# A decoder layer on eight cores: the opening's modulation as columns, filler matmuls, another order of loads, two decay matmuls a tile, moved modulation halves and staggered early up tiles

## The chip, the cores and the metric

The kernel runs on the eight cores of one Trainium2 chip, the same program on each. Its time is the device time of the slowest core in microseconds. Five engines of a core work side by side, each through its own list of instructions in order, and wait for one another by semaphores: TensorE (PE in the profile, its weight loads PEld), VectorE (DVE), ScalarE (ACT), GpSimd (POOL) and SyncE (SP), which issues all loads here.

## What is computed

One layer of a hybrid decoder on 2048 tokens of 1024 values, in f32. A vector `c` gives six modulation vectors by one product with a 1024x6144 matrix. Sub-layer 1 is a modulated RMSNorm, one projection into a state-space mixer (with a causal convolution, a decay per head and a scan over chunks of 128 tokens) and a gated group, and an output projection. Sub-layer 2 is a modulated RMSNorm and a gated MLP of width 2816 with a causal width-3 convolution. A final RMSNorm follows.

```python
mod = (silu(c) @ ada_w + ada_b)                      # sh1, sc1, g1, sh2, sc2, g2
h = rmsnorm(x, norm1_g) * (1 + sc1) + sh1
x = x + g1 * hybrid_mixer(h, ...)                    # decays: exp of sums of dt * a within and after a chunk
h = rmsnorm(x, norm2_g) * (1 + sc2) + sh2
gate, val = split(h @ w_up); x = x + g2 * ((silu(conv3(gate)) * val) @ w_down)
return rmsnorm(x, final_g)
```

## The kernel before, in words

Each core owns 256 tokens (plus a short border) and computes the state of all tokens ahead of them itself: it passes over eight tiles, r = 0 to 7, of which the first seven are earlier tokens (masked where there are none) and the last its own. Values lie with channels on the partitions and tokens along the row. Every product of two full-precision operands is three passes of fp32r matmuls over a high and a low part (`three`, L1494): high by high, low by high, high by low. ScalarE makes the high parts by a copy (`high_w`, `high_h`, `high_a`), VectorE or GpSimd the low ones by a subtraction (`low_w`, `split_h`, `low_a`).

The opening. The first two modulation vectors, sh1 and sc1, are needed before any projection. Their 8 MB of weights come as eight chunks, `ada_raw[:, c]`, one for each group of 128 channels. Half of a chunk's eight slices are weighted and added on VectorE (`chunk_sum`, L970), the other half go through TensorE (`row_first`, L1579): `c_act` is the stationary operand of one column, the weights stream past as 256 columns, and a last matmul adds VectorE's sum. ScalarE copies the resulting row out of PSUM (`mod_row_of`, L597), and `columns_first` (L1591) turns it into two columns by matmuls of one row. VectorE then makes shift and gain of the chunk (`first_mods`, `first_gain`), scales x (`scale_first_x`), ScalarE makes h (`first_h`), VectorE its low part (`low_first_h`), GpSimd masks the border (`mask_first_h`, L511), and `products_first` (L1609) multiplies this chunk with the weights of the first two output tiles. So chunk c's column work stands behind its own row work and behind the products of chunk c-2 in TensorE's list (L1764 to L1772). The order of loads on SP (L416 to L426) is: the vectors, weights unit 0, chunk 0, x of tile 0, small constants, chunks 1 to 7, unit 1, x of tile 1.

The tiles. Each tile has ten outputs q (two of B, eight of x), each 24 matmuls into one of three banks. ScalarE and VectorE apply the convolution (`tap`, `conv`), ScalarE the SiLU, TensorE transposes, VectorE weights the tokens, and `add_state` (L1657) adds to the state. Small work is placed between by hand: VectorE's chain for dt and the norm's inverse root stands in the gaps of the convolution (`beside`, L943). `decay` (L1648) makes the two rows of decay exponents of a tile from five f32 matmuls: sums of `da` within a chunk (`strict`), of the later chunk, and of `later`, the running sum of all tiles already passed (which lie later in the sequence). ScalarE takes the exponential, and `weight_tokens` (L1081) multiplies it with dt and adds this tile's two chunks to `later` in two linked steps. `cumulative` (L1665) does the own tile's sums in seven matmuls. The other four modulation vectors are summed by VectorE in halves (`ada_half`, L1010), each 1024 columns wide, after the outputs that `ADA_WHEN` (L115) lists for a tile, default (4, 5, 6, 7, 8, 8). `dt_product` (L1540) at the head of the next tile waits until VectorE has read the norm's sum out of bank 7 (`stat_read`, L1544).

The MLP. The 22 up tiles j take two banks each in turn of three pairs, so tile j waits for the product of tile j-3 (L1879). The first three tiles are computed before the second norm is known and are put right afterwards (`early_up`, L1206). For every j ScalarE does a tap (L800) and a SiLU (L805), VectorE two convolution steps (L1461, L1463), the product (L1466) and a low part (L1444); a unit's weights are split in between (`high_s`, `low_s`). Before, the loop does this for j = 0, 1, 2, ... strictly one after the other.

Of the kernel before, what the change touches and what calls it, by code (L numbers as in the profile page):

```python
# [21 lines left out]
P = 128  # L22
D, SEQ = 1024, 2048
KD = D // P
# [90 lines left out]
ADA_WHEN = {0: (8, 9), 1: (5, 6, 7, 8), 4: (8, 8, 9, 9)}  # L115
# [21 lines left out]
def build_program():  # L137
# [18 lines left out]
    with ctx:  # L156
# [23 lines left out]
        later = new("later_da", [P, NH])  # L180
# [33 lines left out]
        mod_row = at_("mod_row", [P, 2, 2 * P], F32, xd_at)  # L214
# [56 lines left out]
        b_row = [bank[3 + c][0:1, 0:2 * P] for c in range(2)]  # L271
        b_col = [bank[n][:, 472:474] for n in (5, 2)]
# [4 lines left out]
        def sem(name):  # L277
# [6 lines left out]
        row_mm, row_ok, mod0_mm, mod0_ok = sem("row_mm"), sem("row_ok"), sem("mod0_mm"), sem("mod0_ok")  # L284
# [14 lines left out]
            "dt_mm", "dt_abs", "dt_exp", "da_ok", "dec_mm", "dec_exp", "wgt_ok"))  # L299
        st_done, state_ok = sem("st_done"), sem("state_ok")  # L300
# [99 lines left out]
        def _(sp):  # L400
# [15 lines left out]
            load(0)  # L416
            first_chunk(0)
            sp.dma_start(x_raw[0][:, :, 0:PW], x_pre_d[0]).then_inc(x_in[0], 16)
            sp.dma_start(rows[:].rearrange("p c h -> p (c h)"),
# [3 lines left out]
            for c in range(1, N_ADA):  # L423
                first_chunk(c)
            load(1)
# [115 lines left out]
        def _(act):  # L541
# [55 lines left out]
            def mod_row_of(c):  # L597

                act.wait_ge(row_mm, c + 1)
                if c >= 2:  # L600
                    act.wait_ge(mod0_mm, c - 1)
                A.activation(mod_row[0:1, c % 2, :], b_row[c % 2], ACT.Copy).then_inc(row_ok, 1)

# [68 lines left out]
            high_w(0)  # L672
            mod_row_of(0)
# [4 lines left out]
            for c in range(1, N_ADA):  # L678
                mod_row_of(c)
                first_h(c - 1)  # L680
# [108 lines left out]
            high_s(S_UP + 4)  # L789
            high_s(S_UP + 5)  # L790
            for j in range(KF):
# [10 lines left out]
                if j >= UP_EARLY - 1:  # L802
                    high_s(S_UP + 4 + j)
                act.wait_ge(fconv_ok, j + 1)
                A.activation(xT[:, j % 4, 0:OT], acc[:, j % 4, 0:OT], ACT.Silu).then_inc(fsilu_ok, 1)  # L805
                if j:
                    high_a(j - 1)
# [12 lines left out]
        def _(dve):  # L820
# [189 lines left out]
            def ada_half(n2):  # L1010

                i, half = n2 // 2, n2 % 2
                n, k = ADA_UNIT[i], i % KD
                dve.wait_ge(*raw_full(n))
                part = adasum[:, half * D:(half + 1) * D]
                new_rows = raw[:, n % RAW, half * D:(half + 1) * D]
                if k == 0:
                    dve.wait_ge(*((mod_mm, 1) if i else (row_mm, N_ADA)))
# [62 lines left out]
            def weight_tokens(r):  # L1081
# [4 lines left out]
                link(V.tensor_tensor(later[:], later[:], da[:, 0, :], ALU.add))  # L1086
                link(V.tensor_tensor(later[:], later[:], da[:, 1, :], ALU.add))
# [176 lines left out]
            for k in range(ADA0_SUMMED):  # L1264
                low_w(0, k)
                chunk_sum(0, k)
            for n in range(3):
                x_rstd(0, n)
            chunk_sum(1, 0)
            x_rstd(0, 3)  # L1270
            chunk_sum(1, 1)
            first_mods(0)
            x_rstd(0, 4)
            chunk_sum(1, 2)
            first_gain(0)
            x_rstd(0, 5)
            chunk_sum(1, 3)
            x_rstd(0, 6)
            dt_weights()
            x_rstd(0, 7)  # L1280
            x_rstd(0, 8)
            scale_first_x(0)
            for c in range(2, N_ADA):
                chunk_sum(c, 0)
                low_first_h(c - 2)
# [5 lines left out]
                scale_first_x(c - 1)  # L1291
            low_first_h(KD - 2)
# [159 lines left out]
            for j in range(KF):  # L1452
                if j < UP_EARLY:
                    g, v = up_early(j)
                else:
                    g, v = (bank[n][:, 0:OT] for n in UP_BANKS[j % 3])
                a = acc[:, j % 4, :]
                dve.wait_ge(ftap_ok, j + 1)
                if j < UP_EARLY:
# [4 lines left out]
                                       op0=ALU.mult, op1=ALU.add).then_inc(fconv_ok, 1)  # L1464
                dve.wait_ge(fsilu_ok, j + 1)
                V.tensor_tensor(a[:, 0:OT], xT[:, j % 4, 0:OT], v, ALU.mult).then_inc(up_ok, 1)  # L1466
                if j == UP_EARLY - 1:
                    for early in range(j):
                        low_a(early)
                    low_s(S_UP + 6)  # L1470
                elif j >= UP_EARLY:
                    low_a(j - 1)
                    low_s(S_UP + 4 + j)
# [17 lines left out]
        def _(pe):  # L1491
# [87 lines left out]
            def row_first(c):  # L1579

                unit, n = ada_raw[:, c], 2 * P * c
                pe.wait_ge(ada_in[c], 16)
                pe.wait_ge(cact_ok, 1)
                if c >= 2:
                    pe.wait_ge(row_ok, c - 1)
                for k in range(ADA0_SUMMED, KD):
                    T.matmul(b_row[c % 2], c_act[:, k:k + 1], unit[:, k, :], start=k == ADA0_SUMMED, stop=False)  # L1587
                pe.wait_ge(ada0_ok, ADA0_SUMMED * (c + 1))
                T.matmul(b_row[c % 2], ones[:, 0:1], adasum[:, n:n + 2 * P], start=False, stop=True).then_inc(row_mm, 1)

            def columns_first(c):  # L1591

                pe.wait_ge(row_ok, c + 1)
                if c >= 2:
                    pe.wait_ge(mod0_ok, 2 * (c - 2) + 1)
                for n in range(2):
                    ins = T.matmul(b_col[c % 2][:, n:n + 1], mod_row[0:1, c % 2, n * P:(n + 1) * P], ones[0:1, 0:1],
                                   start=True, stop=True)
# [66 lines left out]
            def cumulative():  # L1665
                pe.wait_ge(da_ok, R + 1)
                pe.wait_ge(mod_ok, 3)
                for c, (_, t) in enumerate(CHUNKS):
                    ins = T.matmul(b_sum[0:t, c, :], tri[0:t, 0:t], da[0:t, c, :], start=True, stop=True)
                for c in range(2):  # L1670
                    T.matmul(b_sum[:, 3 + c, :], strict[:], da[:, c, :], start=True, stop=True)
                    ins = T.matmul(b_sum[:, 5 + c, :], ones[:], da[:, c, :], start=True, stop=True)
# [89 lines left out]

            pe.wait_ge(const_ok, 9)
            for c in range(N_ADA):  # L1764
                row_first(c)
                if c >= 2:
                    products_first(c - 2)
                columns_first(c)
                if c == 0:
                    stat_first()  # L1770
            products_first(KD - 2)
            products_first(KD - 1)  # L1772
# [215 lines left out]
```

## Time and profile before

| | |
|---|---|
| median of 3 runs | 776.04 us (775.61 to 777.24) |
| the profiled execution | 776.36 us, span of its slowest core 775.0 us (cores 770.3 to 775.0) |
| PE busy | 727.7 us, 94% of the span |
| DVE, ACT, POOL busy | 551.6 us (71%), 398.6 us (51%), 215.6 us (28%) |
| chain that ended last | PE 68%, DVE 17%, issue 8%, ACT 3%, DMA 1% |

All times below count from the start of the span. The slices of the page (19.4 us each) show PE at 3, 8, 9, 8 and 7 tenths in the first five and at 9 or more in nearly all others. Stages by the trace: the opening to 64 us, tile 0 to 103, tiles 1 to 6 to 349, the own tile and the mixer to 510, the output projection to 567, the up and down projections to 763, the last norm and the output to the end.

### The profile page before, as it was taken

What the parts mean: (1) busy time and instruction counts of PE and PEld (TensorE: products, weight loads), DVE (VectorE), ACT (ScalarE), POOL (GpSimd) and SP (SyncE); (2) the same over time, 40 slices, a digit from 0 to 9 for tenths busy, and PEclk for the clock granted to TensorE, in tenths of its full rate; (3) what the DMA queues carried; (4) which work ended last, traced back from release to release, by engine and by line L of the source; (5) the groups of instructions that cost most, each with busy time, mean ns of one, the idle gap of its engine ahead of it and who ended that gap; (6) DMA issues with size and microseconds to landing.
All of it is one profiled execution on the core that took longest, in us unless ns stands there. A gap on an engine that the chain in (4) does not pass through costs nothing.

```text
span 775.0 us, 16245 instructions; the slowest of 8 cores (770.3 to 775.0 us)
## 1 busy us (share of the span) xinstructions
PE 727.7 (94%) x5449; PEld 673.8 (87%) x5449; DVE 551.6 (71%) x1125; ACT 398.6 (51%) x621; POOL 215.6 (28%) x217
## 2 busy tenths in 40 slices
PE   3898799999999999999999999999999899999994
PEld 1458699998999989899879889989999899999993
DVE  2557977888787688887657875798887876665443
ACT  3237738382938375654473623445545645545430
POOL 0023545342535244415233665740000000000000
PEclk9898899999999999999999999989999999999998
DMA  8955051504050413134131155434643664535511
GB/s 238 343 192 164 2 164 46 174 21 145 3 164 1 165 55 118 47 98 134 44 109 55 55 159 148 147 146 164 220 162 109 216 219 165 175 123 186 181 45 55
DMA packets 22656, 99.98 MB, mean 129 GB/s; under 512 B 1968, under 2 KB 10416, under 8 KB 13232
## 3 DMA queue, kind: packets, MB, share of 16 engines
q1 hardware_dynamic: 22576, 98.95, 38.9%
q8 instruction: 46, 0.75, 0.4%
q14 instruction: 34, 0.28, 0.1%
HBM read 97.89 MB, written 1.06 MB: 128 GB/s over the span
## 4 chain that ended last, share of the span: by engine, by line
PE 68%; DVE 17%; issue 8%; ACT 3%; DMA 1%; DVEq 1%; ACTq 0%; SPq 0%; POOL 0%; POOLq 0%
PE banks L1498 47%; DVE acc L1044 3%; PE banks L1661 3%; PE bank L1498 3%; DVE adasum L1022 3%; PE banks L1587 2%; PE bank L1549 2%; PE banks L1635 2%; DMA ada_raw<-ada_first 1%; DVE w_lo L1030 1%; PE banks L1719 1%; DVE z_sb L1388 1%; DVE wx_lo L1030 1%; PE banks L1696 1%; PE bank L1575 1%
## 5 line engine op out<-in xcount | busy, mean ns | idle before, releaser
L1498 PE MATMUL banks<-h_hi,wx_hi 128*128 128x260 f32 (+1 forms) x640 | 195.5, 305 | 3.2 <-DVE wx_lo L1030 2.0
L1498 PE MATMUL banks<-h_lo,wx_hi 128*128 128x260 f32 (+1 forms) x640 | 184.4, 288 | 0.0
L1498 PE MATMUL banks<-h_hi,wx_lo 128*128 128x260 f32 (+1 forms) x640 | 184.4, 288 | 0.0
L1044 DVE SCALAR_TENSOR_TENSOR acc<-banks,vecs_sb,acc 128x256 f32<-128x256 f32 (+1 forms) x246 | 117.6, 478 | 60.4 <-ACT acc L624 49.5
L1498 PE MATMUL banks<-h_hi,w_hi 128*128 128x258 f32 (+1 forms) x512 | 151.9, 297 | 2.7 <-DVE acc L1466 2.7
L1498 PE MATMUL banks<-h_hi,w_lo 128*128 128x258 f32 (+1 forms) x512 | 147.4, 288 | 0.0
L1498 PE MATMUL banks<-h_lo,w_hi 128*128 128x258 f32 (+1 forms) x512 | 147.4, 288 | 0.0
L1498 PEld LDWEIGHTS banks<-h_hi,wx_hi 128*128 128x128 f32 x640 | 123.6, 193 | 7.6 <-issue 7.0
L1498 PEld LDWEIGHTS banks<-h_lo,wx_hi 128*128 128x128 f32 x640 | 124.2, 194 | 2.3 <-issue 2.1
L1498 PEld LDWEIGHTS banks<-h_hi,wx_lo 128*128 128x128 f32 x640 | 123.8, 194 | 0.0
L560 ACT ACTIVATE w_hi<-raw 128x2048 fp32r<-128x2048 f32 (+1 forms) x59 | 103.8, 1763 | 32.5 <-PE banks L1498 22.1
L508 POOL TENSOR_TENSOR w_lo<-raw,w_hi 128x512 fp32r<-128x512 f32 x60 | 86.9, 1478 | 93.4 <-ACT w_hi L560 93.4
L1498 PEld LDWEIGHTS banks<-h_hi,w_hi 128*128 128x128 f32 x512 | 99.3, 194 | 5.5 <-issue 5.1
L1030 DVE TENSOR_TENSOR w_lo<-raw,w_hi 128x2048 fp32r<-128x2048 f32 (+1 forms) x44 | 89.7, 2044 | 16.9 <-ACT w_hi L560 16.7
L1498 PEld LDWEIGHTS banks<-h_lo,w_hi 128*128 128x128 f32 x512 | 99.8, 195 | 1.5 <-issue 1.4
L1498 PEld LDWEIGHTS banks<-h_hi,w_lo 128*128 128x128 f32 x512 | 99.6, 195 | 0.0
L624 ACT ACTIVATE acc<-banks,vecs_sb 128x256 f32<-128x256 f32 (+1 forms) x82 | 45.5, 556 | 74.6 <-PE banks L1498 74.4
L538 POOL TENSOR_TENSOR x<-x,rst 128x258 f32<-128x258 f32 x2 | 1.5, 779 | 253.0 <-DVE x L1488 253.0
L485 POOL TENSOR_TENSOR x_raw<-x_raw,rst 128x520 f32<-128x520 f32 (+1 forms) x28 | 33.0, 1212 | 92.7 <-DVE rst L844 92.7
L494 POOL TENSOR_TENSOR h_lo<-x_raw,h_hi 128x260 fp32r<-128x260 f32 (+1 forms) x56 | 42.9, 770 | 44.4 <-ACT x_raw L589 44.0
L476 POOL TENSOR_TENSOR x_sq<-x_sq 128x520 f32<-128x520 f32 (+3 forms) x28 | 38.1, 1372 | 17.5 <-ACT x_sq L577 15.5
L635 ACT ACTIVATE xT<-acc 128x256 f32<-128x256 f32 (+1 forms) x78 | 32.4, 415 | 20.2 <-DVE acc L1044 19.8
(317 smaller groups left out, 1496.1 us busy)
## 6 DMA issues: line engine op xcount, KB each, us to landing
raw<-units SPq DMA_DIRECT2D x64, 1024.0 KB, 5.9
raw<-units SPq DMA_DIRECT2D x16, 704.0 KB, 4.0
ada_raw<-ada_first SPq DMA_DIRECT2D x8, 1024.0 KB, 19.7
x_raw<-x_pre SPq DMA_DIRECT2D x7, 1040.0 KB, 5.6
x_raw<-x_own SPq DMA_DIRECT2D x1, 1048.0 KB, 4.7
x<-x_own SPq DMA_DIRECT2D x1, 1032.0 KB, 12.3
out<-x SPq DMA_DIRECT2D x4, 258.0 KB, 2.8
wsT<-ws_t SPq DMA_DIRECT2D x1, 512.0 KB, 4.5
```

Of the source, the lines that this page charges most:

```text
L476: G.tensor_tensor(x_sq[:, to:to + count, 0:w], x_sq[:, to:to + count, 0:w], x_sq[:, to + half:to + half + count, 0:w], ALU.add).then_inc(s ...
L485: G.tensor_tensor(x, x, rst[:, 0:w].unsqueeze(1).broadcast_to([P, KD // XN_PARTS, w]), ALU.mult).then_inc(xn_ok, 1)
L494: G.tensor_tensor(lo[:, k, 0:w], x_raw[r % 2][:, k, 0:w], hi[:, k, 0:w].bitcast(F32), ALU.subtract).then_inc(hlo_ok, 1)
L508: ins = G.tensor_tensor(lo[:, part], raw[:, n % RAW, part], hi[:, part].bitcast(F32), ALU.subtract)
L560: A.activation(hi[:, 0:size], raw[:, n % RAW, 0:size], ACT.Copy).then_inc(w_hi_ok, 1)
L624: A.activation(acc[:, q % 4, 0:t], bank[q % 3][:, HALO:HALO + t], ACT.Identity, bias=vec("cb", j), scale=vec("cw", 36 + j)).then_inc(tap_o ...
L635: A.activation(dst, acc[:, q % 4, 0:t], ACT.Silu).then_inc(silu_ok, 1)
L1022: V.scalar_tensor_tensor(out=part, in0=new_rows, scalar=c_act[:, k:k + 1], in1=part, op0=ALU.mult, op1=ALU.add).then_inc(ada_ok, 1)
L1030: ins = V.tensor_tensor(lo[:, c], raw[:, n % RAW, c], hi[:, c].bitcast(F32), ALU.subtract)
L1044: ins = V.scalar_tensor_tensor(out=a[:, 0:t], in0=bank[q % 3][:, lo:lo + t], scalar=vec("cw", 12 * (2 - back) + j), in1=a[:, 0:t], op0=ALU ...
L1498: ins = T.matmul(out, w, a, start=first and n == 0, stop=last and n == 2)
L1661: ins = T.matmul(pair[:, g, :], btok[:, r % 2, c, g * P:(g + 1) * P], xdec[:, g, c, :], start=r == 0 and c == 0, stop=r == R - 1 and c == 1)
```

## The change

- Opening: `row_first` and `mod_row_of` go. `columns_first` takes the 128x128 blocks of the chunk as stationary operands and `c_act`'s column as the moving one: eight matmuls of one column, and two more that add VectorE's sum; the result lies in PSUM as columns at once. The columns stand in banks 3, 4 and 5, 6.
- Seven f32 matmuls of 512 columns whose result nobody reads are added: five ahead of everything, two ahead of chunk 3.
- Order of loads: chunk 0, x of tile 0, chunk 1, the constants, chunk 2, unit 0, chunks 3 to 7, and on as before. ScalarE splits unit 0 after the constants, VectorE its quarters within chunks 3 to 5. TensorE's list runs columns three chunks ahead of the products.
- `decay`: two matmuls of 32 columns instead of five of 16. The sums over later tokens of both chunks are kept as two rows; a new step, `later_first`, makes one of them on VectorE in the gap after the third convolution step of output 3, and TensorE waits for it (`later_ok`); `weight_tokens` has one linked step less. `cumulative`: four matmuls instead of seven.
- `ADA_WHEN`: tiles 2 and 5 take (3, 4, 5, 6, 7, 8).
- Up tiles: taps 0 to 2 stand ahead of the loop, the convolution, SiLU and product of tiles 0 to 3 are interleaved, and the split of units 6 and 7 (`S_UP + 6`, `S_UP + 7`) stands between them. A SiLU of `c`, whose result is not used again, stands ahead of the taps.

```diff
-ADA_WHEN = {0: (8, 9), 1: (5, 6, 7, 8), 4: (8, 8, 9, 9)}
+ADA_WHEN = {0: (8, 9), 1: (5, 6, 7, 8), 2: (3, 4, 5, 6, 7, 8), 4: (8, 8, 9, 9), 5: (3, 4, 5, 6, 7, 8)}
...
-        b_row = [bank[3 + c][0:1, 0:2 * P] for c in range(2)]
-        b_col = [bank[n][:, 472:474] for n in (5, 2)]
+        b_col = [t[:, :, 472] for t in (trp, pair)]
...
-            load(0)
             first_chunk(0)
             sp.dma_start(x_raw[0][:, :, 0:PW], x_pre_d[0]).then_inc(x_in[0], 16)
+            first_chunk(1)
...
-            for c in range(1, N_ADA):
+            for c in range(2, N_ADA):
                 first_chunk(c)
+                if c == 2:
+                    load(0)
...
-            high_w(0)
-            mod_row_of(0)
             squares_first()
             act.wait_ge(const_in, 16 * 3)
             A.activation(rows[:, 1, :], rows[:, 1, :], ACT.Exp).then_inc(a_exp, 1)
             A.activation(wdt_parts[:, :, 0, :], wdt_raw[:], ACT.Copy).then_inc(wdt_h, 1)
-            for c in range(1, N_ADA):
-                mod_row_of(c)
-                first_h(c - 1)
+            high_w(0)
+            for k in range(KD - 1):
+                first_h(k)
             high_w1(0)
...
+            A.activation(c_act[:], vecs[:, AT["c"]:AT["c"] + KD], ACT.Silu)
+            for j in range(UP_EARLY):
+                up_tap(j)
+            high_s(S_UP + 6)
+            up_silu(0)
+            up_silu(1)
+            up_tap(3)
+            high_a(0)
+            up_silu(2)
+            high_a(1)
+            high_s(S_UP + 7)
+            up_silu(3)
+            high_a(2)
+            for j in range(UP_EARLY + 1, KF):
+                up_tap(j)
+                high_s(S_UP + 4 + j)
+                up_silu(j)
+                high_a(j - 1)
...
+            def later_first(r):
+
+                dve.wait_ge(da_ok, r + 1)
+                V.tensor_tensor(later[:, 0, :], later[:, 1, :], da[:, 1, :], ALU.add).then_inc(later_ok, 1)
...
+                if at == 11 and r < R:
+                    later_first(r)
...
-                link(V.tensor_tensor(later[:], later[:], da[:, 0, :], ALU.add))
-                link(V.tensor_tensor(later[:], later[:], da[:, 1, :], ALU.add))
+                link(V.tensor_tensor(later[:, 1, :], later[:, 0, :], da[:, 0, :], ALU.add))
...
             for k in range(ADA0_SUMMED):
-                low_w(0, k)
                 chunk_sum(0, k)
...
+            scale_first_x(0)
             dt_weights()
+            scale_first_x(1)
+            low_w(0, 0)
+            low_first_h(0)
+            for c in range(3, N_ADA):
                 chunk_sum(c, 0)
+                if c > 3:
+                    low_first_h(c - 2)
...
+                if c == 3:
+                    low_first_h(1)
+                if c < 6:
+                    low_w(0, c - 2)
...
+            up_conv(0)
+            up_conv(1)
+            up_product(0)
+            up_conv(2)
+            up_product(1)
+            low_s(S_UP + 6)
+            up_product(2)
+            low_a(0)
+            up_conv(3)
+            low_a(1)
+            up_product(3)
+            low_a(2)
+            low_s(S_UP + 7)
...
-            def row_first(c):
...
+            def columns_first(c):
+
+                unit, cols = ada_raw[:, c], 2 * P * c
                 pe.wait_ge(ada_in[c], 16)
                 pe.wait_ge(cact_ok, 1)
+                if c == 1:
+                    pe.wait_ge(stat_read, 1)
                 if c >= 2:
                     pe.wait_ge(mod0_ok, 2 * (c - 2) + 1)
                 for n in range(2):
+                    for k in range(ADA0_SUMMED, KD):
+                        T.matmul(b_col[c % 2][:, n:n + 1], unit[:, k, n * P:(n + 1) * P], c_act[:, k:k + 1],
+                                 start=k == ADA0_SUMMED, stop=False)
+                pe.wait_ge(ada0_ok, ADA0_SUMMED * (c + 1))
+                for n in range(2):
+                    ins = T.matmul(b_col[c % 2][:, n:n + 1], adasum[:, cols + n * P:cols + (n + 1) * P], ones[:, 0:1],
+                                   start=False, stop=True)
                 ins.then_inc(mod0_mm, 1)
...
                 pe.wait_ge(da_ok, r + 1)
-                T.matmul(b_sum[:, 4, :], strict[:], da[:, 1, :], start=True, stop=False)
-                T.matmul(b_sum[:, 4, :], ones[:], later[:], start=False, stop=True)
-                T.matmul(b_sum[:, 3, :], strict[:], da[:, 0, :], start=True, stop=False)
-                T.matmul(b_sum[:, 3, :], ones[:], da[:, 1, :], start=False, stop=False)
-                T.matmul(b_sum[:, 3, :], ones[:], later[:], start=False, stop=True).then_inc(dec_mm, 1)
+                T.matmul(b_sum[:, 3:5, :], strict[:], da[:, 0:2, :], start=True, stop=False)
+                pe.wait_ge(later_ok, r + 1)
+                T.matmul(b_sum[:, 3:5, :], ones[:], later[:], start=False, stop=True).then_inc(dec_mm, 1)
...
+                t, two = SHORT, da[:, 0:2, :]
+                T.matmul(b_sum[0:t, 2, :], tri[0:t, 0:t], da[0:t, 2, :], start=True, stop=True)
+                for at, sums in ((0, tri), (3, strict), (5, ones)):
+                    ins = T.matmul(b_sum[:, at:at + 2, :], sums[:], two, start=True, stop=True)
...
+            def warm(count):
+
+                for _ in range(count):
+                    T.matmul(bank[2][:, 0:512], ones[:], ones[:, 0:1].broadcast_to([P, 512]), start=True, stop=True)
+
+            pe.wait_ge(const_ok, 3)
+            warm(5)
             pe.wait_ge(const_ok, 9)
...
+            columns_first(0)
+            stat_first()
+            columns_first(1)
+            columns_first(2)
+            warm(2)
+            columns_first(3)
+            products_first(0)
+            columns_first(4)
+            products_first(1)
+            columns_first(5)
+            products_first(2)
+            products_first(3)
+            columns_first(6)
+            products_first(4)
+            columns_first(7)
+            products_first(5)
+            products_first(6)
+            products_first(7)
```

## Rows read from the trace of the kernel before

**Rows 1.** The page: chain that ended last, share of the span by engine

```profile
PE 68%; DVE 17%; issue 8%; ACT 3%; DMA 1%; DVEq 1%; ACTq 0%; SPq 0%; POOL 0%; POOLq 0%
```

**Rows 2.** Windows: PE, PEld, DVE, ACT, POOL busy, PEclk, DMA share, GB/s

```profile
2.00:12.00 10.00, 0.00 (x0) 0.00 (x0) 0.71 (x2) 3.40 (x3) 0.78 (x3) 1.00 0.95 265
12.00:24.00 12.00, 11.26 (x34) 6.29 (x35) 3.85 (x9) 4.17 (x8) 0.00 (x0) 1.00 0.91 286
24.00:38.50 14.50, 11.43 (x45) 4.64 (x42) 10.78 (x34) 2.47 (x6) 1.79 (x4) 0.76 1.01 349
35.00:57.00 22.00, 21.66 (x120) 12.19 (x118) 12.77 (x40) 6.72 (x18) 4.50 (x10) 1.00 0.66 230
59.00:65.00 6.00, 5.24 (x24) 4.67 (x23) 2.72 (x6) 4.56 (x8) 1.22 (x3) 0.50 0.35 89
```

**Rows 3.** Timeline of PE, opening: start, us, engine, line, instruction, [idle before]

```profile
12.13 3.57 PE L1587 MATMUL banks<-ada_raw,c_act 128*1 128x256 f32 x8 [12.13 <-DMA ada_raw<-ada_first]
17.16 0.98 PE L1597 MATMUL banks<-ones,mod_row 1*128 1x1 f32 x4 [0.61 <-ACT mod_row L602]
...
44.34 1.89 PE L1587 MATMUL banks<-ada_raw,c_act 128*1 128x256 f32 x8
...
48.01 0.60 PE L1597 MATMUL banks<-ones,mod_row 1*128 1x1 f32 x4
...
61.12 0.56 PE L1616 MATMUL bank<-h_hi,wdt 128*128 128x260 f32 x1 [0.77 <-POOL h_lo L517]
```

**Rows 4.** Timelines of ACT and DVE, opening

```profile
7.96 1.91 ACT L560 ACTIVATE wx_hi<-raw 128x2048 fp32r<-128x2048 f32 x1 [2.70 <-DMA raw<-units]
...
12.25 0.68 DVE L1030 TENSOR_TENSOR wx_lo<-raw,wx_hi 128x512 fp32r<-128x512 f32 x1
...
57.34 0.15 DVE L987 TENSOR_TENSOR mods<-banks,vecs_sb 128x2 f32<-128x2 f32 x1
```

**Rows 5.** Timeline of PE: matmuls of one column, own tile

```profile
359.47 1.84 PE L1575 MATMUL bank<-ones,adasum 128*128 128x1 f32 x16
```

**Rows 6.** Windows around small matmuls: columns as in rows 2

```profile
358.00:366.00 8.00, 8.00 (x72) 7.98 (x70) 6.75 (x15) 3.85 (x6) 5.00 (x4) 1.00 0.06 26
...
464.00:468.00 4.00, 4.00 (x50) 3.75 (x50) 4.00 (x5) 0.39 (x1) 4.00 (x3) 1.00 0.27 104
468.00:471.50 3.50, 3.50 (x19) 3.50 (x18) 2.65 (x2) 0.00 (x0) 2.61 (x2) 0.52 0.00 0
```

**Rows 7.** Timelines of POOL and PE, end of tile 0

```profile
85.08 4.70 POOL L485 TENSOR_TENSOR x_raw<-x_raw,rst 128x520 f32<-128x520 f32 x4 [15.16 <-DVE rst L844]
...
103.28 0.36 PE L1498 MATMUL banks<-h_hi,wx_hi 128*128 128x260 f32 x1 [0.28 <-issue]
```

**Rows 8.** Timelines of PE and DVE, decay of tile 2

```profile
164.84 0.29 PE L1651 MATMUL bank<-da,strict 128*128 128x16 f32 x2
...
165.88 0.37 PE L1498 MATMUL banks<-h_hi,wx_hi 128*128 128x260 f32 x1
...
164.28 0.47 DVE L1044 SCALAR_TENSOR_TENSOR acc<-banks,vecs_sb,acc 128x256 f32<-128x256 f32 x1
```

**Rows 9.** Waits of PE (total, times, longest); timeline of DVE, tile 2

```profile
PE bank L1549 <- DVE ms L873: 3.6, 3, 1.6
...
170.13 1.66 DVE L1044 SCALAR_TENSOR_TENSOR acc<-banks,vecs_sb,acc 128x256 f32<-128x256 f32 x3 [1.96 <-ACT acc L624]
...
182.75 2.47 DVE L1022 SCALAR_TENSOR_TENSOR adasum<-raw,c_act,adasum 128x1024 f32<-128x1024 f32 x2
```

**Rows 10.** Waits of PE, timelines, a window: early up tiles

```profile
PE banks L1498 <- DVE acc L1466: 2.7, 1, 2.7
...
591.67 1.28 ACT L805 ACT_TABLE_LOAD   x1 [6.53 <-DVE acc L1463]
...
603.56 0.42 DVE L1466 TENSOR_TENSOR acc<-xT,banks 128x258 f32<-128x258 f32 x1 [0.61 <-ACT xT L805]
...
604.50:608.00 3.50, 3.50 (x19) 3.50 (x19) 2.90 (x3) 1.92 (x3) 0.00 (x0) 0.52 0.58 234
```

More of the change, by code:

```diff
@@ L179, in build_program @@
                                                   ("dt_b", "dt_e", "dt_s", "dt_q", "dt_p", "dt_t", "da"))
-        later = new("later_da", [P, NH])
+        later = new("later_da", [P, 2, NH])
         sdec, wgt = new("sdec", [P, 2, NH]), new("wgt", [P, 2, NH])
@@ L213, in build_program @@
         xdec = at_("xdec", [P, 2, 2, GROUP_D], F32, xd_at)
-        mod_row = at_("mod_row", [P, 2, 2 * P], F32, xd_at)
         att = at_("att", [P, NH, P], F32, xd_at)
@@ L283, in build_program @@
         raw_in = [sem(f"raw_in{n}") for n in range(RAW)]
-        row_mm, row_ok, mod0_mm, mod0_ok = sem("row_mm"), sem("row_ok"), sem("mod0_mm"), sem("mod0_ok")
+        mod0_mm, mod0_ok = sem("mod0_mm"), sem("mod0_ok")
         sq0_ok, xs0_ok = sem("sq0_ok"), sem("xs0_ok")
@@ L299, in build_program @@
             "dt_mm", "dt_abs", "dt_exp", "da_ok", "dec_mm", "dec_exp", "wgt_ok"))
+        later_ok = sem("later_ok")
         st_done, state_ok = sem("st_done"), sem("state_ok")
@@ L595, in squares_first @@
                     A.activation(x_sq[:, k:k + 2, 0:PW], x_raw[0][:, k:k + 2, 0:PW], ACT.Square).then_inc(sq0_ok, 1)
[L597 to L602, printed above, removed]
             def first_h(k):
@@ L787, in high_a, with up_tap @@
                 A.activation(a_hi[:, j, :], acc[:, j % 4, 0:OT], ACT.Copy).then_inc(ahi_ok, 1)
-            high_s(S_UP + 4)
-            high_s(S_UP + 5)
-            for j in range(KF):
+            def up_tap(j):
                 if j < UP_EARLY:
@@ L801, in _, with up_silu @@
                              scale=vec("fw", 2 * KF + j)).then_inc(ftap_ok, 1)
-                if j >= UP_EARLY - 1:
-                    high_s(S_UP + 4 + j)
+            def up_silu(j):
                 act.wait_ge(fconv_ok, j + 1)
                 A.activation(xT[:, j % 4, 0:OT], acc[:, j % 4, 0:OT], ACT.Silu).then_inc(fsilu_ok, 1)
-                if j:
-                    high_a(j - 1)
+            high_s(S_UP + 4)
+            high_s(S_UP + 5)
+            A.activation(c_act[:], vecs[:, AT["c"]:AT["c"] + KD], ACT.Silu)
[16 more added lines that the diff above has]
+                high_a(j - 1)
             high_a(KF - 1)
@@ L1017, in ada_half @@
                 if k == 0:
-                    dve.wait_ge(*((mod_mm, 1) if i else (row_mm, N_ADA)))
+                    dve.wait_ge(*((mod_mm, 1) if i else (mod0_mm, N_ADA)))
                     V.tensor_scalar(part, new_rows, c_act[:, k:k + 1], None, ALU.mult).then_inc(ada_ok, 1)
@@ L1264, in _ @@
             for k in range(ADA0_SUMMED):
-                low_w(0, k)
                 chunk_sum(0, k)
-            for n in range(3):
+            first_mods(0)
+            first_gain(0)
+            for k in range(3):
+                chunk_sum(1, k)
+            x_rstd(0, 0)
+            chunk_sum(1, 3)
+            for n in range(1, 4):
                 x_rstd(0, n)
[L1269 to L1272, printed above, removed]
+            first_mods(1)
             x_rstd(0, 4)
-            chunk_sum(1, 2)
-            first_gain(0)
+            first_gain(1)
             x_rstd(0, 5)
-            chunk_sum(1, 3)
-            x_rstd(0, 6)
+            for k in range(3):
+                chunk_sum(2, k)
+                x_rstd(0, 6 + k)
+            chunk_sum(2, 3)
+            scale_first_x(0)
             dt_weights()
[L1280 to L1283, printed above, removed]
+            scale_first_x(1)
+            low_w(0, 0)
+            low_first_h(0)
+            for c in range(3, N_ADA):
                 chunk_sum(c, 0)
-                low_first_h(c - 2)
+                if c > 3:
+                    low_first_h(c - 2)
                 chunk_sum(c, 1)
@@ L1451, in _, with gate_and_value, up_conv @@
             low_s(S_UP + 5)
[L1452 to L1457, printed above, removed]
+            def gate_and_value(j):
+                return up_early(j) if j < UP_EARLY else (bank[n][:, 0:OT] for n in UP_BANKS[j % 3])
+            def up_conv(j):
+                (g, _), a = gate_and_value(j), acc[:, j % 4, :]
                 dve.wait_ge(ftap_ok, j + 1)
@@ L1464, in _, with up_product @@
                                        op0=ALU.mult, op1=ALU.add).then_inc(fconv_ok, 1)
+            def up_product(j):
+                _, v = gate_and_value(j)
                 dve.wait_ge(fsilu_ok, j + 1)
[L1466 to L1473, printed above, removed]
+                V.tensor_tensor(acc[:, j % 4, 0:OT], xT[:, j % 4, 0:OT], v, ALU.mult).then_inc(up_ok, 1)
+            up_conv(0)
[11 more added lines that the diff above has]
+            low_s(S_UP + 7)
+            for j in range(UP_EARLY + 1, KF):
+                up_conv(j)
+                up_product(j)
+                low_a(j - 1)
+                low_s(S_UP + 4 + j)
             low_a(KF - 1)
@@ L1577, in mod_columns @@
                     ins.then_inc(mod_mm, 1)
-            def row_first(c):
-                unit, n = ada_raw[:, c], 2 * P * c
+            def columns_first(c):
+                unit, cols = ada_raw[:, c], 2 * P * c
                 pe.wait_ge(ada_in[c], 16)
                 pe.wait_ge(cact_ok, 1)
[L1584 to L1593, printed above, removed]
+                if c == 1:
+                    pe.wait_ge(stat_read, 1)
                 if c >= 2:
@@ L1596, in columns_first @@
                 for n in range(2):
-                    ins = T.matmul(b_col[c % 2][:, n:n + 1], mod_row[0:1, c % 2, n * P:(n + 1) * P], ones[0:1, 0:1],
-                                   start=True, stop=True)
+                    for k in range(ADA0_SUMMED, KD):
[5 more added lines that the diff above has]
+                                   start=False, stop=True)
                 ins.then_inc(mod0_mm, 1)
@@ L1667, in cumulative @@
                 pe.wait_ge(mod_ok, 3)
[L1668 to L1672, printed above, removed]
+                t, two = SHORT, da[:, 0:2, :]
+                T.matmul(b_sum[0:t, 2, :], tri[0:t, 0:t], da[0:t, 2, :], start=True, stop=True)
+                for at, sums in ((0, tri), (3, strict), (5, ones)):
+                    ins = T.matmul(b_sum[:, at:at + 2, :], sums[:], two, start=True, stop=True)
                 ins.then_inc(csum_mm, 1)
@@ L1761, in spatial @@
                 ins.then_inc(tr_done, 1)
-            pe.wait_ge(const_ok, 9)
[L1764 to L1772, printed above, removed]
+            def warm(count):
[3 more added lines that the diff above has]
+            warm(5)
+            pe.wait_ge(const_ok, 9)
+            columns_first(0)
[16 more added lines that the diff above has]
+            products_first(7)
             for q in range(2, NCONV):
```

## The prediction, made before the change was run

> **What bounds the kernel now.** I read the chain of waits first: 68% of the span ends on PE [rows 1], so an edit counts where PE stands idle, where its list holds work that can go, or where it runs at the lower of its two clock levels. Next come PE's own idle gaps, found in its timeline. They are few: most lie ahead of 96 us; behind that, PE waits 3.6 us in three places for VectorE's reading of the norm [rows 9] and 2.7 us once in the up tiles [rows 10]. Third, the windows: in the opening PE is busy 21.66 of 22 us and VectorE only 12.77 [rows 2]. So the opening is bound by PE's list: one chunk takes 48.01 + 0.53 - 44.34 = 4.2 us, of which 1.9 is row work, 0.5 columns, and the rest the closing of the row and eight matmuls of products [rows 3]. One caution: the windows show a clock of 1.00 up to 24 us, but the rows at 12.13 and 17.16 take nearly twice what those at 44.34 and 48.01 take, so they ran at the lower level, 1.2 GHz.
>
> **Opening.** Chunk 7's products, the last, begin at 61.12 [rows 3]; all that follows hangs on them. I lay out the new order.
>
> Loads: the first 1 MB load is used at 7.96 [rows 4], the second arrives at about 12.1 [rows 3]. The bytes ahead of the end of chunk 7 are the same in both orders, 10.7 MB. The windows moved 2.65 MB by 12, 6.1 by 24, 11.1 by 38.5 [rows 2]. At 7.96 some 1.6 MB had moved and 1.2 were due, so a load lands when 0.4 MB more than its end has moved: chunk 3 (6.5 MB) at 26.5, chunk 7 at 38.5, one each 3.0 us.
>
> VectorE: 12.77 us busy over 22/4.2 = 5.2 chunks is 2.4 a chunk; with short waits I take 2.7, and 0.68 more [rows 4] in chunks 3 to 5 for the quarters of unit 0. The statistics, the root and both x scalings stand ahead of chunk 3; I let it begin there at 27.8 instead of 26.5 (an estimate). Then 27.8 + 3 x 3.4 + 2 x 2.7 = 43.4, and with the low part of chunk 6 the shift of chunk 7 is at 44.8.
>
> PE: a chunk's columns are ten f32 matmuls of one column, two instructions each. Sixteen such took 359.47 to 361.17, 0.106 each at the higher clock [rows 5], so 2.1 us; products 1.15. From about 28 (behind the two filler matmuls) five columns and five products end at 28 + 10.5 + 5.8 + 0.7 for waits = 45.0. So the shift of chunk 7 is at 45.1; PE and VectorE are nearly level. Before, from this shift (57.34 [rows 4]) to the last products (61.12) 3.8 us passed; the same chain stays. The last products begin at 48.9, **12.2 us earlier**. Best end: VectorE undelayed and PE hidden, 46, a gain of 15. Worst end: see the rivals.
>
> The order of the Trainium skill's page "TensorE: Matmul & The Clock Gate" (section "LDWEIGHTS (loading the stationary operand)") speaks on this price: a load costs its columns at 1.2 GHz, 107 ns for 128. By it the columns would cost 2.1 us at either clock level, and the first rival below would lose most of its price. The row at 17.16, at the lower level, has 0.98 us for four, 0.245 each [rows 3]; I go by the row.
>
> The five first filler matmuls lie in time in which PE had nothing (before 12.1), as far as they end by about 9; five f32 ones of 512 columns are twice as wide as those of 12.13, whose four took 3.57 us [rows 3], so 8.9 us at the lower level and less once it rises. ScalarE's row copies and the wait for them go. Later loads: units 1 to 3 still come by 51, and ScalarE's splits of units 2 and 3, at 65 and 69 before, move to 53 and 57: no new wait.
>
> **Tile 0.** Its end is POOL's: from 85.08, when the root of tile 1 is ready, POOL works without a gap until PE may start tile 1 at 103.28, and PE waits 0.28 for it [rows 7]. So `later_first`, which stands ahead of that root on VectorE, costs 0.2 here, and the linked step saved behind it brings nothing. **-0.2 us** (ends: -0.5 and +0.3).
>
> **Decay.** Five matmuls took 164.84 to 165.88, 1.04 us, 0.21 each [rows 8]; two remain: 0.62 saved in tiles 1 to 6, where PE hardly idles. Against it the new wait: the third convolution step of output 3 ends at 164.75 [rows 8], `later_first` at about 165.0, and the second matmul would like to start at 165.05. It is level, so up to 0.25 is lost; queued behind on PE are all outputs. I take 0.5 x 6 = **3.0 us** (ends 0 and 3.9). `cumulative` drops three matmuls: **0.6**.
>
> **Modulation halves.** In tile 2 VectorE runs two halves after output 8, 2.47 us, and PE waits for the norm's reading behind them; tile 5 is alike, and with a small one in tile 1 the three waits sum to 3.6, the longest 1.6 [rows 9]. One half, 1.2 us, moves to output 3. Its cover is VectorE's idle 1.96 us before output 5 [rows 9]; the convolution of output 4 gets later, for which PE has three banks. 2 x 1.2 = **2.4 us** (ends 0 and 3.1).
>
> **Up tiles.** PE runs out of banks because the product of tile 3 ends at 603.98, and waits 2.65 us, from 601.5 [rows 10]. Then the clock is at 0.52 for 3.5 us (19 matmuls instead of the usual 29 at 0.12), 1.5 us more by my count. New order: the table load of 1.28 us, at 591.67 before, where VectorE stood waiting [rows 10], lies ahead of tap 0 in ScalarE's idle 6.5 us. Going step by step with the old durations, tap 2 ends at 589.0, unit 6's high part at 590.9, SiLU 0 at 592.2, products 0, 1, 2 at 593.1, 594.6, 597.2, convolution 3 at 598.7, product 3 at 599.9, and unit 6's low part at 596.8, all ahead of 601.5. Unit 7 and product 4 (604.3) are ahead of PE's next need, 48 matmuls of 0.12 later, at 607.3. So the wait goes and the clock stays up: **4.2 us** (ends 0 and 4.2). Next late is nothing until the end; PE has no gap to 763 but this one.
>
> **Sum.** 12.2 - 0.2 + 3.0 + 0.6 + 2.4 + 4.2 = 22.2. The profiled execution took 776.36 us (span 775.0), 0.3 over the median; 776.36 - 22.2 = 754.2, against the median 753.9. I say 754.
>
> **Rivals.**
>
> 1. *The opening stays at the lower clock level.* A list of one-column matmuls may not hold the clock. For it: between 464 and 468 PE looks busy throughout, with 50 instructions, most of them small, and the clock is at 0.52 right after; for the other side, at 358 to 366 two groups of sixteen one-column matmuls stand among full ones and it stays at 1.00 [rows 6]. Neither stretch has as many as the new opening, two thirds of PE's time. Price: 0.23 each, 4.6 a chunk, products 24 in 5.24 us, 0.22 each, 1.75 [rows 2]. From 28.9: 5 x 4.6 + 5 x 1.75 = 31.8, columns of 7 done at 60.7, last products at 64.5 (62.5 at 0.21 each), 1.4 to 3.4 later than before instead of 12.2 earlier. Time 754 + 14.6 = 768.
> The Trainium skill's page "TensorE: Matmul & The Clock Gate" (section "Loop structure matters more than you think") says that a loop whose matmuls wait for a DMA between bursts runs cold; by that rule this rival is the outcome, 768. The trace agrees so far that the windows show 0.50 after waits [rows 2].
>
> 2. *Slower than before: the column matmuls cost as much as the old row matmuls at the lower level.* Place: chunks 3 to 7. Price: 3.57 us for eight instructions [rows 3], 0.43 each in the steady part, 8.6 a chunk: 28.9 + 5 x 8.6 + 7 x 2.2 = 87, last products 26 later, 754 + 12.2 + 26 = 792. It decides from the point where the opening loses the other 10 us, at 0.27 an instruction. Against it: 0.245 in the one row at that level [rows 3].
>
> 3. *The edits behind the opening do nothing.* The decay's wait eats what two matmuls save, and VectorE, not the place of one half, sets tiles 2 and 5: 754 + 5.4 = 760. For it: the level times in rows 8. Against it: the idle 1.96 in rows 9.
>
> **How the numbers follow.** Forecast 0.60, rival 1 0.21, rival 3 0.14, rival 2 0.05. The forecast's own range is 748 to 760, from its ends (opening +3, decay and halves +1.6, or -5 from these). To 8 in 10 it must reach to rival 1 up to its mean, so 748 to 768. A measurement of this kernel cannot tell 0.2% (1.6 us) from no change; forecast and rivals 1 and 3 are beyond it by far. Faster 0.93, same 0.02, slower 0.05.
>
> **What would show it.** Last products near 49, tile 1's first output near 91; PEclk at 1.00 from 28 to 48 (0.5 there means rival 1, and 20 instructions of 0.23); `decay` at 0.42 us with no idle ahead of its second matmul; no wait for L873's successor above 0.5 in tiles 2 and 5; no PE gap and no 0.5 in the up tiles. The prediction is wrong if the clock falls in the opening, or if a load or VectorE, not PE, makes chunk 7's columns later than 47.

## The result, and the profile after

The changed kernel takes 769.78 us (median of 8 runs), the kernel before 776.4 beside it. The ratio is 0.9911, 95% interval 0.9899 to 0.9924: faster by about 7 us (0.9%), where 22 were forecast, and outside the range of 748 to 768. What came is close to the first rival, the opening at the lower clock level, which said 768. In some runs the cores of one die show a lower granted clock and end some per cent later; all ratios here, and the medians of the experiments, leave such runs out.

The profiled execution took 771.04 us. The spans of its cores show more than their maximum does (spans and mean granted clock, kernel after):

```profile
core 0: 768.5 us, clock 0.957
...
core 2: 756.4 us, clock 0.970
...
core 6: 769.7 us, clock 0.951
core 7: 769.2 us, clock 0.955
```

One list of instructions ran on all eight cores, and one core was finished at 756.4, near the forecast. The time is that of the slowest, 13 us later. The windows over the opening tell the two apart (columns as in [rows 2], core 2 and then core 6; PEclk is the granted clock, 1.00 at the upper level of 2.4 GHz and 0.50 at the lower of 1.2):

```profile
core 2: us, PE busy (x) PEld busy (x) DVE busy (x) ACT busy (x) POOL busy (x), PEclk, DMA share, GB/s
24.00:45.00 21.00, 21.00 (x102) 18.93 (x101) 14.95 (x42) 5.34 (x12) 4.49 (x12) 0.58 1.00 339
24.00:65.00 41.00, 39.92 (x225) 36.82 (x224) 25.99 (x69) 17.40 (x27) 11.12 (x20) 0.70 0.73 252
...
core 6: us, PE busy (x) PEld busy (x) DVE busy (x) ACT busy (x) POOL busy (x), PEclk, DMA share, GB/s
24.00:45.00 21.00, 20.64 (x85) 18.52 (x85) 15.63 (x44) 6.26 (x11) 3.40 (x9) 0.50 1.00 340
24.00:65.00 41.00, 40.62 (x176) 38.20 (x176) 23.06 (x65) 10.90 (x19) 5.83 (x16) 0.50 0.62 217
```

PE is busy nearly without a break on both, at a granted clock of 0.50 on core 6, the lower of the two levels, from 24 to 65. On core 2 it comes back for some stretches. From 24 to 45 four of the eight cores (0, 3, 6, 7) are at 0.50 and four at 0.58. What that does to the products of the chunks shows in the line of their first weight load (duration in ns, then start of the first and of the last; core 2 and then core 6):

```profile
L1657 PEld LDWEIGHTS bank<-h_hi,wdt x8: 186/333/334, 30.1 to 55.7; 128*128 128x128 f32 x8
```

```profile
L1657 PEld LDWEIGHTS bank<-h_hi,wdt x8: 286/333/334, 35.4 to 65.2; 128*128 128x128 f32 x8
```

On core 6 in detail (timeline of PE, kernel after):

```profile
7.97 1.92 PE L1634 MATMUL banks<-c_act,ada_raw 128*128 128x1 f32 x16
...
27.76 3.76 PE L1804 MATMUL banks<-ones 128*128 128x512 f32 x4
31.31 3.41 PE L1634 MATMUL banks<-c_act,ada_raw 128*128 128x1 f32 x16
...
37.32 3.41 PE L1634 MATMUL banks<-c_act,ada_raw 128*128 128x1 f32 x16
...
43.32 3.41 PE L1634 MATMUL banks<-c_act,ada_raw 128*128 128x1 f32 x16
46.58 0.99 PE L1638 MATMUL banks<-ones,adasum 128*128 128x1 f32 x4
47.44 0.57 PE L1657 MATMUL bank<-h_hi,wdt 128*128 128x260 f32 x1
...
65.21 0.56 PE L1657 MATMUL bank<-h_hi,wdt 128*128 128x260 f32 x1 [0.22 <-POOL h_lo L518]
...
107.71 0.36 PE L1542 MATMUL banks<-h_hi,wx_hi 128*128 128x260 f32 x1 [0.88 <-POOL h_lo L500]
```

Sixteen one-column instructions (eight f32 matmuls of two each) took 1.92 us (0.12 each) at the upper level, and 3.41 (0.213 each) once the clock was at 0.50. The last products start at 65.21, against 61.12 before [rows 3]: the new opening made the slowest core 4.1 us later. Over all eight cores of the two profiles they start between 59.2 and 62.2 before, and between 55.8 and 66.4 after: 0.6 us later on the mean, 4.2 on the latest core. Yet the span is 5.3 us shorter (775.0 to 769.7), so the rest, behind the last products, gained 9.4. PE's waits after (us in total, times, longest) show them:

```profile
PE bank L1694 <- DVE later_da L957: 1.1, 3, 0.5
...
PE bank L1593 <- DVE ms L884: 1.0, 2, 0.5
```

The wait for the norm's reading is 1.0 us in all, 0.5 at most, instead of 3.6 and 1.6 [rows 9]. The wait for the early up tiles [rows 10] is not in the list any more, and the clock there is at 1.00 (windows):

```profile
596.00:604.00 8.00, 8.00 (x69) 8.00 (x69) 7.00 (x10) 5.87 (x8) 0.00 (x0) 1.00 0.60 201
```

New is the decay's wait for `later_da`, 1.1 us in three places, and at the end of tile 0 the 0.28 of [rows 7] has become 0.88 (the last row of PE's timeline above).

### The profile page after: what moved, and what is told of

It is laid out like the page before. It is cut to its first block, busy times and chain, and to the rows that moved or that the text cites. A ratio compares the mean times of both kernels' runs of the same rounds, so it can differ in the third digit from the quotient of the medians.

```text
span 769.7 us, 16247 instructions; the slowest of 8 cores (756.4 to 769.7 us)
## 1 busy us (share of the span) xinstructions
PE 735.3 (96%) x5463; PEld 692.3 (90%) x5463; DVE 555.1 (72%) x1125; ACT 396.6 (52%) x614; POOL 215.2 (28%) x217
## 4 chain that ended last, share of the span: by engine, by line
PE 74%; DVE 12%; issue 7%; ACT 3%; DMA 1%; POOL 1%; DVEq 1%; SPq 0%; ACTq 0%; POOLq 0%
PE banks L1542 54%; DVE acc L1062 3%; PE bank L1542 3%; PE banks L1634 2%; DVE adasum L1040 2%; PE banks L1700 2%; PE bank L1593 2%; PE banks L1676 1%; DMA x_raw<-x_pre 1%; PE banks L1757 1%; DVE z_sb L1414 1%; PE banks L1734 1%; PE banks L1647 1%; PE bank L1619 1%; PE banks L1638 1%
```

## The experiments

All are measured in rounds with the kernel before on the same chip, and the times stand beside that.

**Columns or waits?** The first run keeps every wait, load, weight and instruction of the opening, and widens only what the one-column matmuls stream: 96 times the same column, into an unused part of the same banks. The two matmuls that add VectorE's sum are widened alike (left out below).

```
- b_col = [t[:, :, 472] for t in (trp, pair)]
+ b_col = [t[:, :, 400:496] for t in (trp, pair)]
- T.matmul(b_col[c % 2][:, n:n + 1], unit[:, k, n * P:(n + 1) * P], c_act[:, k:k + 1],
+ T.matmul(b_col[c % 2][:, n, :], unit[:, k, n * P:(n + 1) * P],
+          c_act[:, k:k + 1].broadcast_to([P, 96]),
...
- V.tensor_tensor(both, b_col[c % 2], bias, ALU.add)
+ V.tensor_tensor(both, b_col[c % 2][:, :, 0], bias, ALU.add)
```

> The kernel after, with the moving operand of the opening's one-column matmuls made 96 columns wide (the same column 96 times over, in an unused part of the same banks; VectorE reads the first). Same number of instructions, same weights, same waits. Theory A, the granted clock is lost because TensorE's list in the opening is nearly all matmuls of one column: the clock of the stretch from 22 to 67 us returns to the upper level on the slow cores, a chunk's 32 instructions take about half of the 6.0 us that they take in the kernel after, the last products come near 49 to 50 us instead of 65.2, and the time falls to 754 to 757. Rival B, the clock is lost because TensorE waits for the chunks between its bursts: the waits are untouched, so the stretch stays at the lower level, the last products stay at 64 to 66 and the time at 768 to 771. Rival C, the opening is bound by the landing of the chunks and not by the clock: the clock may rise but the last products stay past 60.

Measured: 756.13 us beside 774.62, ratio 0.9762 (0.974 to 0.9785). The windows of cores 2 and 6 again:

```profile
core 2: us, PE busy (x) PEld busy (x) DVE busy (x) ACT busy (x) POOL busy (x), PEclk, DMA share, GB/s
24.00:45.00 21.00, 18.80 (x147) 17.03 (x147) 19.04 (x56) 7.24 (x13) 5.62 (x12) 1.00 0.99 336
...
core 6: us, PE busy (x) PEld busy (x) DVE busy (x) ACT busy (x) POOL busy (x), PEclk, DMA share, GB/s
24.00:45.00 21.00, 18.59 (x147) 17.11 (x146) 18.86 (x55) 5.83 (x14) 5.66 (x12) 1.00 1.00 338
24.00:65.00 41.00, 34.30 (x262) 31.29 (x261) 33.44 (x95) 20.49 (x33) 12.10 (x20) 1.00 0.80 270
```

PE now stands idle 2.4 of the 21 us on core 6, where it stood idle 0.36 in the kernel after, and runs at 1.00 where it ran at 0.50. More waiting, and the level held: what PE streams decides here, not its waits. Five cores are at 1.00 in this window; the other three are at 0.92, 0.92 and 0.86, and the one at 0.86 has no idle time in it. All eight cores end within 748.0 to 753.6, and their last products start between 48.2 and 51.4. The timeline of PE on core 6:

```profile
39.99 1.92 PE L1635 MATMUL banks<-c_act,ada_raw 128*128 128x96 f32 x16
41.75 0.61 PE L1640 MATMUL banks<-ones,adasum 128*128 128x96 f32 x4
...
43.17 1.92 PE L1635 MATMUL banks<-c_act,ada_raw 128*128 128x96 f32 x16
...
47.35 0.36 PE L1659 MATMUL bank<-h_hi,wdt 128*128 128x260 f32 x1 [0.79 <-POOL h_lo L519]
...
50.07 0.36 PE L1659 MATMUL bank<-h_hi,wdt 128*128 128x260 f32 x1 [1.53 <-POOL h_lo L519]
```

Sixteen instructions take 1.92 us, what sixteen of one column took at the upper level (7.97 above): the 95 further columns cost nothing. A chunk takes 3.2 us (39.99 to 43.17) and the last products start at 50.07. In this kernel the two waits for GpSimd, 0.79 and 1.53, are what is late next.

**The rest without the opening.** The kernel before with the decay, the halves and the staggered tiles of the change, and its own opening (loads, rows, VectorE's and ScalarE's order); as a difference from the kernel after:

```
- pe.wait_ge(const_ok, 3)
- warm(5)
...
- columns_first(6)
- products_first(4)
...
+ for c in range(N_ADA):
+     row_first(c)
...
```

> The kernel before with everything of the change but the opening: two decay matmuls a tile, the joined cumulative sums, modulation halves moved ahead, early up tiles staggered; load order, rows and products of the opening as before. If the terms of the prediction behind the opening hold (0.6 + 3.0 + 2.4 + 4.2 less 0.2, about 10), the time is 766.4 of 776.4; from the trace of the kernel after, which gained 9.4 from its last products on, 767. Then the new opening by itself costs about 3 us in the time of the slowest core. If those edits move nothing (the third rival of the prediction), 775 to 777.

Measured: 765.52 us beside 774.62, ratio 0.988 (0.9858 to 0.9903), so 9.3 us by the ratio (7.5 to 11.0), where the terms say 10.0. It is ahead of the whole change (0.9911), though the two intervals overlap a little: the new opening, as it stands, costs time instead of saving 12.2 us, 2.4 us by the ratios and 4.1 by the last products of the slowest core. With the level held it saves: from 765.52 to 756.13 is 9.4 us, on one chip.

**The warming matmuls.** Two runs leave all seven out, one the middle two, and one is the kernel after once more, for a comparison on one chip.

```
  pe.wait_ge(const_ok, 3)
- warm(5)
...
  columns_first(2)
- warm(2)
  columns_first(3)
```

The run without the middle two keeps the first five.

> The kernel after without its seven warming matmuls. Theory A (the level is lost to the one-column matmuls that follow, whatever came before): the slow cores fall to the lower level anyway, and the time is that of the kernel after within 2 us, 768 to 772. If the warming matmuls hold the upper level for a part of the chunks, the lower stretch starts earlier, the last products come later than 65.2 by up to 4 us, and the time is 771 to 775.

Measured: 765.88 us, ratio 0.9893 (0.9864 to 0.9921). Below both cases of the expectation. The level falls on every core without them too, as theory A said (0.50 to 0.51 from 24 to 45), but the time came out lower than with them, though the ratio alone does not tell it from 0.9911.

> The kernel after without the two warming matmuls between the chunks 2 and 3; the five at the start stay. In the kernel after those two took 3.76 us on the slowest core at the lower level, and the kernel without any of the seven came out at 766.2 against 769.8. Theory: the two are the loss, since the level falls in spite of them and they stand in TensorE's order ahead of chunk 3; time 765.5 to 767. Rival: the five at the start cost it, by bringing the level up early and so its fall early; time 769 to 771.

Measured: 767.16 us, ratio 0.9899 (0.9884 to 0.9914), just above the upper end of the theory's range and below that of its rival.

> The kernel after, unchanged, beside the next three on one chip. 769 to 771; it is here so that the price of the warming matmuls is read within one chip.

> The kernel after without its seven warming matmuls, a second time. If they cost time (the two in the middle took 3.76 us at the lower level), 1.5 to 4 us faster than the kernel after on this chip. If what the runs so far showed was the difference between chips, within 1 us of it.

Measured: 769.1 with the warming matmuls, ratio 0.9917 (0.99 to 0.9934), and 767.37 without, ratio 0.9897 (0.9878 to 0.9916). That is 1.7 us in favour of none, with intervals that overlap a little. No run shows a gain from the matmuls, though four cores reach 0.58 from 24 to 45 with them in the first profile, and none more than 0.53 in the two without. That they cost 1 to 2 us is likely: their row at 27.76 takes 3.76 us, and the last products of the latest core start at 66.4 in both profiles with all seven, at 63.0 and 63.8 in the two without, and at 64.0 with the first five. The times don't settle it.

**Wide columns without warming.**

> The 96-column operand of the first run and no warming matmuls. Theory A: the wide matmuls bring the level up by themselves, so the time is that of the first run within 2 us, 754 to 758. If the warming matmuls are what the level needs at the start, the chunks run at the lower level as in the kernel after, last products near 65, and the time is 766 to 771.

Measured: 755.28 us, ratio 0.9755 (0.9733 to 0.9777). The windows of core 6 (as in [rows 2]):

```profile
24.00:38.50 14.50, 11.37 (x72) 11.10 (x72) 11.92 (x35) 5.35 (x9) 3.38 (x8) 0.76 1.00 338
35.00:57.00 22.00, 20.31 (x157) 19.65 (x157) 14.77 (x39) 10.79 (x17) 5.34 (x12) 0.91 0.78 264
```

The level falls, 0.76 in the one window and 0.91 in the next, but it comes back by itself, and the time is that of the first run. So neither the warming matmuls nor an unbroken upper level is needed: with 96 columns the clock returned, where with one column it stayed at 0.50 from 24 to 65 on core 6.

**The terms behind the opening, one by one**, each alone in the kernel before.

```
e5: - five matmuls a tile (strict x2, ones x3)   + two of 32 columns, later_first ahead of them
e6: + ADA_WHEN: 2: (3, 4, 5, 6, 7, 8), 5: (3, 4, 5, 6, 7, 8)
e7: + up_tap, up_conv, up_product in the staggered order
```

> The kernel before with the decay edit alone: two matmuls a tile in place of five, the extra sum on VectorE ahead of them, cumulative sums joined. By the prediction's terms 3.0 and 0.6 less up to 0.25 a tile where TensorE waits for the new sum: faster by 2.4 to 3.6 us. If TensorE's five small matmuls were covered by the waits for VectorE around them, 0 to 1 us.

Measured: 772.38 beside 774.84 us, ratio 0.9962 (0.9948 to 0.9976), 2.9 us by the ratio.

> The kernel before with the modulation halves moved ahead into tiles 2 and 5 and nothing else. By the prediction's term faster by 2.4 us. If the halves only move the load of VectorE from one stage into another that is as full, within 0.5 us of before; if tiles 2 and 5 have no slack on VectorE, slower by up to 2.4 us.

Measured: 772.89 us, ratio 0.9971 (0.996 to 0.9982), 2.2 us by the ratio.

> The kernel before with the early up tiles staggered and nothing else. By the prediction's terms faster by 4.2 us, of which 2.65 is the wait and 1.5 the level of the clock after it. If only the wait goes and the clock falls anyway, 2.7; if the stagger only moves the wait behind the early tiles, 0 to 1.

Measured: 771.15 us, ratio 0.9948 (0.9934 to 0.9962), 4.0 us by the ratio (2.9 to 5.1, so more than the wait of 2.65 alone). In PE's waits of this last one the norm's reading stands as before, and the wait for the up tiles of [rows 10] is gone; what is left of waits for `acc` is another (the line of the convolution in front):

```profile
PE bank L1586 <- DVE ms L892: 3.7, 3, 1.6
...
PE banks L1535 <- DVE acc L1063: 1.0, 1, 1.0
```

The three sum to 9.1, and together they gave 9.3 (7.5 to 11.0): there is no sign that a gain is counted twice.

**The wide opening once more, and its next wait.**

> The 96-column operand without warming matmuls, a second time: 9 to 11 us faster than the kernel of the second run here, 0.974 to 0.977 of before.

Measured: 756.28 us beside 775.37, ratio 0.9754 (0.9732 to 0.9776), 11.1 us below the one-column kernel without warming on the same chip (767.37); spans of the cores 749.9 to 755.7.

```
- products_first(4)
- columns_first(7)
+ columns_first(7)
+ products_first(4)
```

> As the run before it, with the columns of the last chunk ahead of the products of the fifth in TensorE's order. In the trace with the 96-column operand TensorE waits 0.8 and 1.5 us for GpSimd ahead of the last two products, at the end of a chain that begins with the columns of the last chunk. If that chain starts earlier, the last products come up to 0.9 us sooner and the time is lower by 0.5 to 0.9. If VectorE's sums of the last chunk set the chain instead, the same within 0.3 or slower by up to 0.5, as the products wait behind the columns.

Measured: 755.64 us, ratio 0.9746 (0.9728 to 0.9764). Against 0.9754 that is 0.08%, within what these runs can tell: no gain is shown. The trace of its slowest core shows what held chunk 7 (timelines of PE and VectorE, from two views):

```profile
46.49 0.61 PE L1640 MATMUL banks<-ones,adasum 128*128 128x96 f32 x4
...
47.66 0.43 DVE L1026 TENSOR_TENSOR h_lo<-x_raw,h_hi 128x260 fp32r<-128x260 f32 x1 [1.11 <-ACT x_raw L604]
48.01 0.15 DVE L1006 TENSOR_TENSOR mods<-banks,vecs_sb 128x2 f32<-128x2 f32 x1
```

The columns were done at 47.1, and VectorE's last sum of the chunk at 46.15, but VectorE took the columns only at 48.01, behind the low part of chunk 6, for which it had waited 1.11 us on ScalarE. So in this profile neither the place of the columns nor VectorE's sums is the limit, but the step of chunk 6 that stands ahead in VectorE's list; no run moves that step.

The version with 96 columns beats both kernels in four measurements, by 2.4 to 2.5% against before, 1.5 to 1.7 percentage points more than the change as made.

## Why the prediction was wrong, step by step

- **What failed is the opening's term, in its step that a chunk's columns take "0.106 each at the higher clock", so 2.1 us.** The count of 20 instructions held; the level did not. At the lower level a chunk's columns took 4.2 us (43.32 to 46.58 + 0.99; counted like the 0.106, from 43.32 to the next row at 46.58, 0.204 each) and a whole chunk 6.0 (37.32 to 43.32) where 2.1 + 1.15 were worked out, and +12.2 became -4.1. With the level held (96 columns) the same list gave the last products at 50.07 instead of the 48.9 worked out, 11.1 us earlier than before, and 9.4 in the medians: order, counts, loads and VectorE's share in the term were right to about a microsecond in the trace (VectorE took chunk 7's columns at 46.28, where 45.1 was worked out, and from there to the last products the same 3.8 us passed as before).
- **Where the choice went wrong.** The level came from rows in which one-column groups stand among full matmuls and the clock stays at 1.00 [rows 6]. The prediction noted that neither stretch has as many as the opening, and still gave the rival 0.21 against 0.60. The other half of the same group, 0.52 right behind 50 mostly small instructions in busy time, was the row that was like the case.
- **The first rival is what happened, in mechanism and nearly in size.** It said 64.5 for the last products, or 62.5 at 0.21 an instruction. Measured were 0.213 and 65.21: the lower price, and the start of chunk 3 later, at 31.31 instead of 28.9, since the two filler matmuls themselves ran at the lower level (3.76 us).
- **The rival's other reading falls.** The Trainium skill's page "TensorE: Matmul & The Clock Gate" (section "Loop structure matters more than you think") lays a cold engine to waits for DMA between bursts. In this case the run with more idle time is the one at 1.00, and the one with 0.36 us of it is at 0.50: the outcome agreed with what that rule would have given, but the cause it names was not at work here. The waits ahead of the 0.50 in [rows 2] were not for a DMA either: PE waited for GpSimd there (0.77 in [rows 3]).
- **The weight load's price.** By the same page of the Trainium skill, "TensorE: Matmul & The Clock Gate" (section "LDWEIGHTS (loading the stationary operand)"), a load of 128 columns takes 107 ns, which the prediction set against the row at the lower level. The trace disagrees, and the measurement decides: 0.12 an instruction at 1.00 and 0.213 at 0.50, so the whole stream follows the clock. The choice of the row over the rule was right, and it was not carried into the forecast.
- **Tile 0**, -0.2: 42.16 us from the last products to tile 1 before, 42.5 after (65.21 to 107.71), so -0.3; not tried by itself.
- **Decay and cumulative**, 3.6: 2.9 by itself. Of 0.62 a tile the wait for `later_da` takes 1.1 in three tiles of the trace, 0.5 at the longest where 0.25 was the bound.
- **Halves**, 2.4: 2.2. **Up tiles**, 4.2: 4.0, with the wait and the fall of the clock behind it both gone. Together 9.3 of 10.0; the third rival falls.
- **The second rival** (0.43 an instruction) falls by the measured 0.213.

What stays open: why the same list leaves one core at the lower level from 24 to 65 and lets another rise and fall. The cores that are slow differ between the two runs of this kernel: core 2 was the fastest in the first profile (756.4), core 0 in the second (756.4).

## What to carry to other kernels

A list of one-column matmuls with full weight loads is priced at the lower clock level, until a row of the same density shows the upper one; and the time goes by the core on which it stays there longest. Where such a list can't be avoided, widen the moving operand into PSUM that is free: it cost nothing in PE's time here and gave about 12 us (0.9911 to 0.9762). Only 1 and 96 columns were tried; how many are needed is open. The warming matmuls put into the list did not hold the level that the list itself loses, and they ran at its price (3.76 us for four instructions, 1.92 in the run with 96 columns).

## What the runs showed of the hardware

- One moving column or 96 take the same time with a full f32 weight load ahead, 0.12 us an instruction at 1.00 (1.92 for sixteen in both kernels).
- The lower level slows the whole stream to nearly half, loads too: 0.213 an instruction at 0.50, and the first load of a chunk's products goes from 186 to 333 ns.
- A busy PE is no sign of a held clock: 20.64 of 21 us busy at 0.50, 18.59 of 21 at 1.00.
- Eight cores with one program left the lower level at different times, so their last products lay between 55.8 and 66.4 us, and the time went by the late ones: the mean was 0.6 us later than before, the latest core 4.2.
